# Splitting x once and keeping the parts in DRAM, GLU rows by phase through DRAM, and another order of attention work

**Trace summary.** How to read it: one execution, slowest core, us unless ns; L and a number is a source line. 1 busy time by engine, 2 the same in 40 slices (tenths; PEclk the granted TensorE clock), 3 DMA queues, 4 the chain that set the end, 5 groups by cost and what they waited for, 6 DMA issues and landing times.

```text
span 1270.0 us, 18373 instructions
## 1 busy us (share of the span) xinstructions
PE 1223.4 (96%) x6397; PEld 1021.7 (80%) x6397; DVE 958.5 (75%) x968; ACT 716.7 (56%) x882; POOL 406.9 (32%) x397
## 2 busy tenths in 40 slices
PE   6999988899999999889999999999999999999998
PEld 5887976778788888478888888888888888877886
DVE  5223866788794225879999999999999999986662
ACT  4213315656672122357778777877777777764221
POOL 1000006675142000034554445443554445530000
PEclk9999999999999999999999999999999999999999
DMA  7831001100244121489999999999999999975521
GB/s 261 170 63 28 14 18 59 34 24 5 79 153 173 67 69 47 149 292 381 375 378 382 381 375 364 377 378 380 385 397 386 406 401 397 397 292 200 166 92 58
DMA packets 79569, 287.45 MB, mean 226 GB/s; under 512 B 32865, under 2 KB 35617, under 8 KB 54175
## 3 DMA queue, kind: packets, MB, share of 16 engines
q1 hardware_dynamic: 69294, 268.93, 57.2%
q0 software_dynamic: 10224, 17.85, 3.7%
HBM read 275.60 MB, written 30.60 MB: 241 GB/s over the span
## 4 chain that ended last, share of the span: by engine, by line
PE 54%; DVE 3%; DMA 1%; issue 1%; ACT 0%; POOLq 0%; POOL 0%; SPq 0%; DVEq 0%; ACTq 0%
PE ps L463 17%; PE ps L465 17%; PE ps L464 17%; PE ps L1932 4%; PE ps L1939 1%; DVE whl L444 1%; DMA mem<-y_rows 0%; DMA mem<-h_rows,mem 0%; DVE mem L1768 0%; DVE mem L1871 0%; DVE mem L1870 0%; DMA y_rows<-mem 0%; PE ps L2294 0%; DVE mem L1760 0%; DVE ahl L444 0%
## 5 line engine op out<-in xcount | busy, mean ns | idle before, releaser
L444 DVE TENSOR_TENSOR whl<-mem,whl 128x2048 fp32r<-128x2048 f32 (+2 forms) x216 | 489.5, 2268 | 36.7 <-ACT whl L1199 25.5
L463 PE MATMUL ps<-whl,ahl 128*128 128x512 f32 x1136 | 449.5, 396 | 4.7 <-DVE ahl L444 2.6
L1199 ACT ACTIVATE whl<-mem 128x2048 fp32r<-128x2048 f32 x202 | 387.3, 1919 | 96.4 <-PE ps L465 96.4
L465 PE MATMUL ps<-whl,ahl 128*128 128x512 f32 x1136 | 437.6, 385 | 0.0
L464 PE MATMUL ps<-whl,ahl 128*128 128x512 f32 x1136 | 436.9, 385 | 0.0
L463 PEld LDWEIGHTS ps<-whl,ahl 128*128 128x128 f32 x1136 | 215.4, 190 | 46.3 <-DVE whl L444 3.9
L465 PEld LDWEIGHTS ps<-whl,ahl 128*128 128x128 f32 x1136 | 214.4, 189 | 43.8
L464 PEld LDWEIGHTS ps<-whl,ahl 128*128 128x128 f32 x1136 | 215.0, 189 | 39.5
L900 POOL DMA_INDIRECT y_rows<-mem x35 | 94.0, 2687 | 293.1 <-DVE mem L1808 292.3
L785 POOL TENSOR_SCALAR mem<-mem 128x1 f32<-128x1 f32 (+2 forms) x68 | 20.4, 301 | 393.3 <-ACT mem L976 362.0
L976 ACT ACTIVATE mem<-mem 128x1024 bf16<-128x1024 f32 (+1 forms) x54 | 49.1, 909 | 161.8 <-DVE mem L1717 97.1
(11 more groups left out here) (231 smaller groups left out, 1325.9 us busy)
## 6 DMA issues: line engine op xcount, KB each, us to landing
mem<-in_w_e_gate SPq DMA_DIRECT2D x66, 1024.0 KB, 8.0
mem<-in_w_e_up SPq DMA_DIRECT2D x66, 1024.0 KB, 7.9
mem<-in_w_e_down SPq DMA_DIRECT2D x66, 1024.0 KB, 8.0
mem<-in_x_prompt SPq DMA_DIRECT2D x24, 512.0 KB, 3.4
mem<-y_rows SPq DMA_DIRECT2D x16, 512.0 KB, 4.8
mem<-in_w_in SPq DMA_DIRECT2D x4, 1024.0 KB, 11.5
mem<-in_w_out SPq DMA_DIRECT2D x4, 1024.0 KB, 6.3
h_rows<-mem SPq DMA_DIRECT2D x8, 512.0 KB, 2.6
```

Source lines behind the costliest of these rows:

```text
L444: return which.tensor_tensor(out, full, hi.bitcast(F32), ALU.subtract)
L463: nc.tensor.matmul(out, act_hi, whl[:, 0, w_at], start=first, stop=False)
L465: return nc.tensor.matmul(out, act_lo, whl[:, 0, w_at], start=False, stop=last)
L1199: nc.scalar.activation(whl[:, 0, slot * CH:(slot + 1) * CH], raw[c], ACT.Copy).then_inc(s_mhi, jobs)
```

**Old kernel.**

| | before |
|---|---|
| median of three runs | 1278.44 us |
| profiled execution, its own time | 1271.74 us |
| its span | 1270.0 us |
| PE matmul busy | 1223.4 us (96%) |
| DVE busy | 958.5 us (75%) |
| ACT busy | 716.7 us (56%) |
| POOL busy | 406.9 us (32%) |
| DMA moved | 287.45 MB, mean 226 GB/s |

**Task.**

```python
def mixer_project(x, lp):
    z = rms_norm(x, lp['g_mix']) @ lp['w_in']       # q | k | v | GLU value | GLU gate
    q, k, v, a, b = jnp.split(z, IN_SPLITS, axis=-1)
    q = rms_norm(q.reshape(B, T, N_HEADS, HEAD_DIM), lp['g_q'])
    k = rms_norm(k.reshape(B, T, N_KV_HEADS, HEAD_DIM), lp['g_k'])
    ...
    u = a * jax.nn.sigmoid(b)
    return q, k, v, u
...
o = band_attention(q, k, v, ...)                    # 8 heads of 64, window 128, chunks of 64
c = causal_depthwise(u_with_30_rows_ahead, lp['w_dw'], lp['b_dw'])
...
c = jax.nn.silu(layer_norm(c, lp['g_cn'], lp['b_cn'])) @ lp['w_pw'] + lp['b_pw']
x = x + jnp.concatenate([rms_norm(o, lp['g_oa']), rms_norm(c, lp['g_oc'])], axis=-1) @ lp['w_out']
...
x = x + moe_ffn(...)                                # top 1 of 4 groups, top 2 of 8 experts
gate = jax.nn.sigmoid(rms_norm(x, lp['g_ple']) @ lp['w_ple_gate'])
return x + gate * (p @ lp['w_ple_proj'])
```

**Change tried.** The gain of the first norm goes into the weights when they are split, and the reciprocal root is applied behind the product; q and k need no root, since their own norm takes it in through its epsilon, and v and the GLU take it as a scale. x is turned and split once, in row order, and the parts are written to DRAM; the second pass loads the parts. GLU rows are written to DRAM tile by tile and read back by phase, so channel groups are now strided by 32. The last quad of the convolution stands behind the first tile's q, k, v. In the loop, the next tile's first q, k, v part stands ahead of the attending, or from tile 4 behind it, and one of two swish transposes stands between scores and attending. The gain of the last norm goes into its weights in the same way, and x2 is turned before its root is known.

```diff
+            for at, k in gained_parts(j):
+                last = nc.scalar.activation(hi[at], buffer[at], ACT.Copy, scale=1.0 if k is None else gains[:, k:k + 1])
...
+        def gained_lo(out, hi, full, k):
+            return nc.vector.scalar_tensor_tensor(out, full, gains[:, k:k + 1], hi.bitcast(F32), ALU.mult, ALU.subtract)
...
+            def keep_parts(n):
+                sp.wait_ge(s_xl, 2 * n + 2)
+                sp.dma_start(XD[n], x_parts(n)).then_inc(s_xo[n % 2], 16)
+
+            def load_parts(t):
...
+                if t >= 2:
+                    sp.wait_ge(s_z, NT + t - 1)
+                sp.dma_start(x_parts(NT + t), XD[t]).then_inc(s_x[(NT + t) % 2], 16)
+
+            def glu_by_phase(t):
+                sp.wait_ge(s_u, t + 1)
+                sp.dma_start(UD[t * P:(t + 1) * P], u_tile[t % 2]).then_inc(s_uo, 16)
+                sp.wait_ge(s_uo, 16 * (t + 1))
+                n = P // PH
+                sp.dma_start(u_all[t * n:(t + 1) * n], UD[t * P:(t + 1) * P].rearrange("(p s) c -> p s c", s=PH)).then_inc(s_ui, 16)
...
-            sp.dma_start(gmix, a["g_mix"][0].partition_broadcast(P)).then_inc(s_gm, 16)
+            for i, name in enumerate(("g_mix", "g_ple")):
+                sp.dma_start(gain_rows[i * KD:(i + 1) * KD], a[name][0].rearrange("(k p) -> k p", p=P)).then_inc(s_gn, 16)
...
-            def x_norm(n):
...
-                nc.vector.scalar_tensor_tensor(xb[n % 2], xb[n % 2], r, gmix, ALU.mult, ALU.mult).then_inc(s_xn, 1)
...
-                nc.vector.scalar_tensor_tensor(out, gate, 1.0, value, ALU.add, ALU.mult).then_inc(s_u, 1)
+                chain(nc.vector.tensor_scalar(pT[:, 0:C], pT[:, 0:C], 1.0, rsx[:, t:t + 1], ALU.add, ALU.mult))
+                nc.vector.tensor_tensor(out, gate, value, ALU.mult).then_inc(s_u, 1)
...
+                    g = 4 * q + i
+                    ins = nc.vector.tensor_tensor(conv_groups[:, :, :, g], bank(7 - q % 2)[:, i * P:(i + 1) * P].rearrange("p (s c) -> p s c", s=PH),
+                                                  bdw_groups[:, :, g].unsqueeze(1).broadcast_to([P, PH, CG]), ALU.add)
...
-            def x2_norm(t):
...
-                nc.vector.scalar_tensor_tensor(xn3[t % 2], R[:, t, :], rsx[:, t:t + 1], gple, ALU.mult, ALU.mult).then_inc(s_3n, 1)
...
-                pe.wait_ge(s_u, TS)
+                pe.wait_ge(s_ui, 16 * TS)
...
-                    rows = u_all[:, 4 * k + i, :, :].rearrange("p s c -> p (s c)")
+                    rows = u_groups[:, 4 * k + i, :]
...
-            x_transpose(NT + 1, 0, 0, xb[(NT + 1) % 2])
             for pair in range(4):
                 qkv(0, pair)
-            x_turned(0, 1)
+            conv_quad(7)
             qkv(1, 0)
+            qk_turned(0)
             qkv(1, 1)
-            qk_turned(0)
+            score(0, 0)
             qkv(1, 2)
-            score(0, 0)
-            x_turned(0, 0)
             qkv(1, 3)
             prob_transpose(0, 0)
             score(0, 1)
+            qkv(2, 0)
             attend(0, 0)
             for t in range(1, TS):
-                qkv(t + 1, 0)
+                if t == 1:
+                    qkv(t + 1, 1, (0,))
                 qk_turned(t)
-                qkv(t + 1, 1)
-                x_turned(t, 1)
+                qkv(t + 1, 1, (1,) if t == 1 else (0, 1))
+                if t == 1:
+                    prob_transpose(t - 1, 1)
                 score(t, 0)
-                prob_transpose(t - 1, 1)
-                if t + 2 < NT:
-                    x_turned(t, 0)
+                if t > 1:
+                    prob_transpose(t - 1, 1)
                 qkv(t + 1, 2, (0,))
                 attend(t - 1, 1)
...
                 score(t, 1)
-                attend(t, 0)
-                if t >= 4:
+                if t < 4:
+                    qkv(t + 2, 0)
+                    attend(t, 0)
+                else:
                     turn_conv(2 * t - 7)
+                    attend(t, 0)
+                    if t + 2 < NT:
+                        qkv(t + 2, 0)
...
             def x2_transpose(t):
-                pe.wait_ge(s_3n, t + 1)
+                pe.wait_ge(s_x2, t + 1)
```

More of the change, by code:

```diff
@@ L63, in sem @@
             return ctx.enter_context(nc.semaphore(name))
-        CONST, B_SIZE = 1524, 8576
+        CONST, B_SIZE = 1548, 8576
         RAW_MOE = 6 * CH
@@ L114, in build_step @@
         same = take(CG)
+        gains = take(2 * KD)
+        epsm = take(NT)
         assert top[0] <= CONST, top[0]
@@ L130, in build_step @@
         taps_in = R[:, TS - 1, C:2 * C]
-        u_all = mem[:, A0:A0 + 2 * CH].rearrange("p (g s c) -> p g s c", g=NGR, s=PH)
-        conv = R[:, 0:TS, C:2 * C]
+        u_all = mem[:, A0:A0 + 2 * CH].rearrange("p (s n) -> p s n", s=PH)
+        u_groups = mem[:, A0:A0 + 2 * CH].rearrange("p (m g) -> p g m", g=NGR)
+        conv_groups = R[:, 0:TS, C:2 * C].rearrange("p s (c g) -> p s c g", g=NGR)
         c_t = [mem[:, U0 + i * C:U0 + (i + 1) * C] for i in range(8)]
@@ L141, in build_step @@
         xb = [take(D) for _ in range(2)]
-        gmix = take(D)
+        spare = take(D)
+        u_tile = [spare[:, 0:C], spare[:, C:2 * C]]
         gqk = take(QW + KVW)
@@ L154, in build_step @@
         assert top[0] <= B0 + B_SIZE, top[0] - B0
+        gain_rows = S[0:2 * KD, C + KVW:C + KVW + P]
         wc = [S[:, 0:TW * CG], kT_region[:, 0:TW * CG], bias_all[:, NGR * TW:NGR * TW + TW * CG],
-              qkn[:, 0:TW * CG], pT[:, 0:TW * CG]]
+              spare[:, 0:TW * CG], pT[:, 0:TW * CG]]
         NWC = len(wc)
@@ L225, in build_step @@
         yb = [[take(D) for _ in range(2)] for _ in range(3)]
-        xn3 = [take(D) for _ in range(2)]
         fin = [take(D) for _ in range(2)]
         assert top[0] <= A0 + RAW_MOE
-        gple = mem[:, P:P + D]
         tg = [y, graw[:, 0:D]]
@@ L242, in build_step @@
         late_banks = [(4, 7), (0, 1), (2, 3)]
+        XD = nc.dram_tensor("x_parts", (NT, P, 2, D), F32).ap()
+        UD = nc.dram_tensor("glu_rows", (SEQ, C), F32).ap()
         TD = nc.dram_tensor("taps_by_channel", (C, TAPS), F32).ap()
@@ L253, in build_step @@
         s_st = sem("conv_state_in")
-        s_gm = sem("mixer_gain_then_pointwise_bias_then_late_gains_in")
-        s_uo = sem("conv_state_out")
+        s_gm = sem("pointwise_bias_then_late_gains_in")
+        s_gn = sem("norm_gains_in")
+        s_gt = sem("norm_gains_turned_then_by_row")
+        s_uo = sem("glu_rows_out")
+        s_ui = sem("glu_rows_by_phase_in")
+        s_xo = [sem("x_parts_out_0"), sem("x_parts_out_1")]
         s_cv = sem("cache_v_in")
@@ L440, in mixer_hi, with gained_parts @@
             region_free(eng, j)
-            nc.scalar.activation(chunk_view(j, 0), buffer, ACT.Copy).then_inc(s_whi, 1)
+            hi = chunk_view(j, 0)
+            for at, k in gained_parts(j):
+                last = nc.scalar.activation(hi[at], buffer[at], ACT.Copy, scale=1.0 if k is None else gains[:, k:k + 1])
+            last.then_inc(s_whi, 1)
         def lo_part(which, out, hi, full):
             return which.tensor_tensor(out, full, hi.bitcast(F32), ALU.subtract)
+        def gained_lo(out, hi, full, k):
+            return nc.vector.scalar_tensor_tensor(out, full, gains[:, k:k + 1], hi.bitcast(F32), ALU.mult, ALU.subtract)
+        def gained_parts(j):
+            whole = slice(None)
+            if j < 4:
+                return [((whole, i), 2 * j + i) for i in range(2)]
+            if j in J_QKV:
+                k, h = 2 * J_QKV.index(j), C // 2
+                return [((whole, 0), k), ((whole, 1, slice(0, h)), k), ((whole, 1, slice(h, C)), k + 1), ((whole, 2), k + 1)]
+            return [((whole,), None)]
         def mixer_lo(eng, which, signal, j):
             eng.wait_ge(s_whi, lo_count(j))
-            lo_part(which, chunk_view(j, 1), chunk_view(j, 0), chunk_buffer(j)[0]).then_inc(signal, 1)
+            hi, lo, full = chunk_view(j, 0), chunk_view(j, 1), chunk_buffer(j)[0]
+            for at, k in gained_parts(j):
+                last = lo_part(which, lo[at], hi[at], full[at]) if k is None else gained_lo(lo[at], hi[at], full[at], k)
+            last.then_inc(signal, 1)
         def weights_ready(eng, j):
@@ L471, in x_source, with x_parts, parts_out, turned @@
             return a["x_prompt"][0, t * P:(t + 1) * P, :] if t < TS else a["x_sample"][0]
[L473 to L477, removed]
+        def x_parts(n):
+            return ahl[:, n % 2, :, :].bitcast(F32)
+        def parts_out(eng, n):
+            eng.wait_ge(s_xo[n % 2], 16 * (n // 2 + 1))
+        def turned(n):
+            return n if n < NT else n - NT
         def project_banks(i):
@@ L535, in load_x @@
                 t = n % NT
[L536 to L541, removed]
+                if 2 <= n < NT:
+                    sp.wait_ge(s_xt, 2 * n - 2)
+                    sp.wait_ge(s_ss, n - 1)
+                elif n in (2 * NT, 2 * NT + 1):
+                    sp.wait_ge(s_xt, 2 * NT)
+                elif n > 2 * NT:
```

(163 more changed lines are left out.)

76 lines of the change are left out of this document (16 added, 60 removed).

**Outcome.** New time over old: 1.0039, so close to no change.

The changed kernel takes 1281.07 us (median of 16 runs, 1278.63 to 1283.03) against 1275.2 us before on the same chips (16 runs, 1270.35 to 1279.67): a ratio of 1.0039, 95% interval 1.0025 to 1.0053. By the ratio it is slower by 5 us (5.9 us between the medians) where 14 us of gain were forecast, and its time lies outside the forecast's 1253 to 1275 us.

The account below looks back on a forecast made before the run. TensorE was taken to bound the changed stages. Second-pass transposes 9.5, waits ahead of them 3.9, start 2.5 and last stage 0.9 make 16.8 us; less 3 us, about 14 us: 1264 us, between 1253 and 1275.

Parts of the forecast that it names:

- GLU round trip through DRAM: First pass: writing GLU rows to DRAM and reading them back must fit beneath the last tile's product; no separate size.
- 3 us taken off for all new waits: Deduction from the 16.8 us sum, as some gain comes back as waiting, leaving about 14 us.
- The slower side: Convolution held up, attention gives back the transposes: some 20 us of new waits, near 1285 us; slower by over 0.5%: 0.08.
- The transposes of the second pass: Second pass over x: 72 transposes leave TensorE, worth 9.5 us, and the waits just ahead, 3.9 us, go too.
- The wait ahead of attending: Attention loop: wait for ScalarE, 5.8 us before; with transposes gone as filler, some gain comes back as waiting.
- The start: First product stands behind the weights alone, not root and norm, and their first chunk lands earlier: 2.5 us gained.
- The last stage: End of the kernel: the 0.91 us for the normed x2 goes, counted as 0.9 us.

**Why the prediction was wrong.**

The main cause of the measured slowdown is the order of work on SyncE's queue, which issues the loads and writes one after another. The change makes this queue wait for each GLU write to land before it issues the read by phase, 21.5 us over the four writes ahead of a block of 22 small loads. It reached that block 23.75 us later (89.58 against 65.83 us); the block takes 25 us to issue, and the load of the sample tile's x behind it went out at 115.03 us instead of 90.59 us. TensorE waited 21.1 us for it. With that block alone moved behind the first load of split parts the kernel took 1258.02 us where the kernel before took 1276.52 us. Its ratio to the kernel before is 0.9868, that of the changed kernel 1.0039: some 22 us are the price of the queue's order (23 us between the medians, 1281.07 and 1258.02 us). It takes both parts: with the block in place and each read by phase issued one tile later, the kernel took 1269.04 us, and about half came back.

- **The step that failed** is the forecast's line that the GLU round trip through DRAM "must fit beneath the last tile's product", with 3 us taken off for all new waits. It counted the round trip as a transfer behind one product, not as time of the queue that issues the loads; with the small loads behind it, it cost some 22 us there. The kernel before had little room: the sample tile's x was taken at 95.53 us before, and ScalarE waited for it even there; after, it was taken at 119.35 us, 23.8 us later, and TensorE waited 21.1 us. So an estimate of the room is the difference, 2.7 us.
- **The slower side was half seen.** The strongest way to a slower kernel was told as strided convolution output, a two-step GLU and the round trip holding up the convolution, with some 20 us of new waits and attention giving back its gain. The size of the new wait fits by luck: it comes ahead of the convolution and through x, and attention gave nothing back.
- **The transposes of the second pass**, 9.5 us with 3.9 us of waits ahead of them, less 3 us given back: right in size. Of the 3.9 us, though, 1.1 us stood ahead of transposes at 374 and 379 us, which the change keeps and which wait 1.1 us after it too; 2.8 us could go. From the first transposes of GLU phases to those of the sample tile's convolution the time went from 221.4 to 209.3 us, 12.1 us less; with the small loads moved behind the first load of parts it was 209.4 us. PE's groups of 180 to 412 us of the kernel after answer to the ones read before the change:

```profile
L2130 PE MATMUL ps<-mem 128*128 128x64 f32 x272 | 33.4, 276 | 1.0
...
L2115 PE MATMUL ps<-mem 128*128 128x128 f32 x136 | 19.0, 283 | 5.8 <-ACT mem L1123 5.1 <-ACT mem L1160 0.7
...
L2090 PE MATMUL ps<-mem 128*128 128x128 f32 x36 | 5.9, 285 | 3.0 <-DVE mem L1506 3.0
...
L1969 PE MATMUL ps<-mem 128*128 128x128 f32 x28 | 3.9, 277 | 1.1 <-DVE ahl L454 0.9 <-issue 0.3
```

  The wait ahead of attending fell from 5.8 to 1.0 us, that ahead of turned probabilities stayed (5.2 and 5.8 us), that ahead of turned q and k rose from 1.0 to 3.0 us: the loop waits at other places, not for longer (9.8 us at these three against 12.0 us).
- **The start**, 2.5 us expected, brought nothing: the first product began at 12.45 us before and at 12.47 us after. The weight chunk landed hardly earlier without the broadcast gain ahead of it (ScalarE took it at 9.39 us before, at 9.26 us after): SyncE issued it no earlier, at 1.68 us before and 1.99 us after, since two loads of gains now stand ahead of it instead of one. And the high part of x, turned by about 6.7 us, stands behind the chunk in ScalarE's program; the other order was not tried:

```profile
4.69 1.97 PE L1969 MATMUL ps<-mem 128*128 128x128 f32 x8
...
9.26 1.15 ACT L481 ACTIVATE whl<-mem 128x1024 fp32r<-128x1024 f32 x1 [3.88 <-DMA mem<-in_w_in]
10.31 1.06 ACT L1053 ACTIVATE ahl<-ps 128x512 fp32r<-128x512 f32 x2
...
12.47 0.77 PE L489 MATMUL ps<-whl,ahl 128*128 128x512 f32 x1 [5.81 <-DVE ahl L454]
```

- **The last stage** gave what was said: from the start of its filling products to its first transposes 6.88 us before (1149.71 to 1156.59) and 5.80 us after (1160.79 to 1166.59), 1.1 us for the 0.9 us forecast.
- **What stays open.** The kernel with the small loads moved is 10.6 us shorter in its profiled span (1259.4 against 1270.0 us), while its ratio of 0.9868 to 1276.52 us means 16.8 us, with an interval of 12 to 22 us; it rests on four runs. How much of the queue's lateness is owed to fuller DMA engines, through longer writes and longer issues, was not separated. Some 1.6 us of the attention gain are lost again between the transposes of the sample tile's convolution and the output projection (34.03 us before, 35.60 us after); this was not followed up.

**What to carry to other kernels.**

A queue that issues transfers in program order is to be planned like an engine: write down when it reaches each issue, as for TensorE, before a wait is put on it. A write that is waited out there delays every load behind it, also those that have nothing to do with it (here 21.5 us of such waits, then 25 us of small issues, ahead of one load of 256 KB), and many small loads belong where nothing urgent stands behind them. Moving the one late load ahead did not help while the queue itself was behind: with only the sample tile's x issued ahead of the small loads the kernel took 1279.49 us, and the wait turned up at the next transfers in the queue, the writes of parts and of GLU rows.

**What the runs showed of the hardware.**

Issuing is dear beside what is moved: in the changed kernel four router weight loads of 32 KB took 11.24 us to issue, 2.8 us each, with a median of 5.3 us from issue to landing, and 22 small loads took 25.45 us; the sample tile's x, 256 KB, took 0.55 us. The Trainium skill, "DMA: Bandwidth & Descriptors", section "Issuing engines are not separate DMA queues", calls the time that a sequencer needs to initiate a transfer usually small relative to the transfer; for these router weight loads it was over half of the time to landing, and the measurement decides.

How long a write takes to land goes with what stands ahead of it. With the small loads moved behind the first load of parts, the GLU write of 256 KB that had no write of parts just ahead landed within 2.0 us of the start of its issue; the one before it, issued right behind 1 MB of parts, took 6.4 us:

```profile
106.03 0.42 SPq L579 DMA_DIRECT2D x_parts<-ahl  x1
106.49 0.43 SPq L594 DMA_DIRECT2D glu_rows<-mem  x1
112.88 0.32 SPq L597 DMA_DIRECT2D mem<-glu_rows  x1
115.47 0.32 SPq L594 DMA_DIRECT2D glu_rows<-mem  x1
117.49 0.32 SPq L597 DMA_DIRECT2D mem<-glu_rows  x1
```

L597 is the read that waits for the write of L594. In the changed kernel the queue waited 4.1 to 7.0 us for the seven writes right behind parts and 2.5 us for the last one. The Trainium skill, "DMA: Bandwidth & Descriptors", section "Anatomy of one DMA — SWDGE (gpsimd) path", says that a wait for a semaphore happens on the issuing sequencer before dispatch. The section describes transfers issued by GpSimd; these traces agree for SyncE, since with each read by phase issued one tile later the queue's waits for writes fell from 40.6 to 12.2 us and the sample tile's x went out 13.8 us earlier.

The long wait also cost clock. While TensorE stood still, from 115.0 to 121.8 us of the changed kernel, the granted clock was 0.50. After the wait it was 0.59 from 121.8 to 126.0 us and 1.00 from 126.0 to 130.0 us; of the two levels, 1.2 and 2.4 GHz, most of the first stretch ran at the lower one, and eight transposes took 1.94 us there against 1.03 us at full clock in the kernel before. The first transposes of GLU phases came 22.8 us late for a wait of 21.1 us.
